# Two per-head norms of an RWKV-7 mixer, with their statistics kept once per head

### What does this kernel compute?

```python
kk = heads(k * k_k)
kk = kk / jnp.maximum(jnp.sqrt(jnp.sum(kk * kk, axis=-1, keepdims=True)), 1e-12)
...
_, y = lax.scan(step, s0, (...))          # the recurrence, fed with r, decay, k, v, kk, iclr
mean = jnp.mean(y, axis=-1, keepdims=True)
var = jnp.mean(jnp.square(y - mean), axis=-1, keepdims=True)
y = ((y - mean) * lax.rsqrt(var + RWKV_LN_EPS)).reshape(bsz, seq, W) * ln_w + ln_b
```

### What does the change do?

The sums of squares use every fourth column of `bones`, so that tile `j` writes 32 partitions of one column group: 16 partitions per head, 128x256 for all eight heads. Root, clamp and reciprocal work on these 256 columns. Then eight products with a broadcast column of `ident` copy one partition of each head to the 64 partitions of the head, into the same PSUM banks, in two steps that are separated by a wait for the first. The multiplies read the factors from PSUM. In the list of VectorE the first norm's clamp and reciprocal move ahead of the product of `RT`; in TensorE's list the gate's products follow the variance sums at once; ScalarE has a step between the second root and `ln`.

```diff
@@ -1503,16 +1503,16 @@
             e.wait_ge(*rw.a.at("rt", hf))
             e.tensor_copy(PCE[:, :, :], RT[:, :, 63::64]).then_inc(*rw.v.up(("pce", hf)))
             yield 0.5
+            e.wait_ge(*rw.a.at("rn", hf))
+            e.tensor_scalar(RN[:, 0, :], RN[:, 0, :], 1e-12, None, MAX).then_inc(*rw.v.up())
+            e.wait_ge(*rw.v.now())
+            e.reciprocal(RN[:, 0, :], RN[:, 0, :]).then_inc(*rw.v.up(("rn", hf)))
             e.wait_ge(*rw.v.at("pce", hf))
             e.tensor_tensor(RT[:, :, :], RT[:, :, :], rr, MUL).then_inc(*rw.v.up(("rt", hf)))
             yield
-            e.wait_ge(*rw.a.at("rn", hf))
-            e.tensor_scalar(RN, RN, 1e-12, None, MAX).then_inc(*rw.v.up())
-            e.wait_ge(*rw.v.now())
-            e.reciprocal(RN, RN).then_inc(*rw.v.up())
-            yield 0.5
-            e.wait_ge(*rw.v.now())
-            e.tensor_tensor(KK[:, :, :], KK[:, :, :], RN, MUL).then_inc(*rw.v.up(("kk", hf)))
+            yield 0.5
+            e.wait_ge(*rw.p.at("nb", hf))
+            e.tensor_tensor(KK[:, :, :], KK[:, :, :], two(4), MUL).then_inc(*rw.v.up(("kk", hf)))
             e.wait_ge(*rw.v.now())
             e.wait_ge(*rw.a.at("eld", hf))
             e.scalar_tensor_tensor(LD[:, :, :], LD[:, :, :], -1.0, KK[:, :, :], MUL, MUL).then_inc(*rw.v.up(("al", hf)))
@@ -1539,10 +1539,10 @@
             e.scalar_tensor_tensor(LD[:, :, :], two(4), -1.0 / 64, LD[:, :, :], MUL, ADD).then_inc(*rw.v.up(("centred", hf)))
             yield
             e.wait_ge(*rw.a.at("sd", hf))
-            e.reciprocal(IC[:, :, :], IC[:, :, :]).then_inc(*rw.v.up())
-            e.wait_ge(*rw.v.now())
-            e.tensor_tensor(LD[:, :, :], LD[:, :, :], IC[:, :, :], MUL).then_inc(*rw.v.up(("normed", hf)))
-            yield
+            e.reciprocal(IC[:, 0, :], IC[:, 0, :]).then_inc(*rw.v.up(("sd", hf)))
+            yield
+            e.wait_ge(*rw.p.at("vb", hf))
+            e.tensor_tensor(LD[:, :, :], LD[:, :, :], two(6), MUL).then_inc(*rw.v.up(("normed", hf)))
             e.wait_ge(*rw.a.at("ln", hf))
             e.tensor_tensor(rr, rr, LD[:, :, :], ADD).then_inc(*rw.v.up())
             e.wait_ge(*rw.v.now())
@@ -1634,7 +1634,7 @@
             e.activation(CC[:, :, :], CC[:, :, :], ACT.Exp, scale=-1.0).then_inc(*rw.a.up(("ec", hf)))
             yield 0.5
             e.wait_ge(*rw.p.at("n2", hf))
-            e.activation(RN, two(4), ACT.Sqrt).then_inc(*rw.a.up(("rn", hf)))
+            e.activation(RN[:, 0, :], PSUM[:, 4, 0:T], ACT.Sqrt).then_inc(*rw.a.up(("rn", hf)))
             yield 0.5
             yield
             yield 0.5
@@ -1652,12 +1652,12 @@
             e.activation(KK[:, :, :], LD[:, :, :], ACT.Square).then_inc(*rw.a.up(("vsq", hf)))
             yield
             e.wait_ge(*rw.p.at("var", hf))
-            e.activation(IC[:, :, :], two(6), ACT.Sqrt, bias=col("eps64"), scale=1.0 / 64).then_inc(*rw.a.up(("sd", hf)))
+            e.activation(IC[:, 0, :], PSUM[:, 6, 0:T], ACT.Sqrt, bias=col("eps64"), scale=1.0 / 64).then_inc(*rw.a.up(("sd", hf)))
+            yield
             e.wait_ge(*rw.v.at("normed", hf))
             for j in range(4):
                 x = e.activation(LD[:, j, :], LD[:, j, :], ACT.Identity, scale=col("ln_w", p0 + j), bias=col("ln_b", p0 + j))
             x.then_inc(*rw.a.up(("ln", hf)))
-            yield
             yield f"half{hf}"
 
         def pair_a(e, hf, tq):
@@ -1694,6 +1694,25 @@
             e.activation(LD[:, :, 128 * tq:128 * tq + 128].rearrange("p j (b t) -> p b j t", b=2), both_banks(tq, 1),
                          ACT.Copy).then_inc(*rw.a.up(("y1", *t.key)))
             yield 0.5
+
+        def head_sums(e, bank, src):
+            for j in range(4):
+                x = e.matmul(PSUM[32 * j:32 * j + 32, bank, 0:T], bones[:, 0::4], src[:, j, :], start=True, stop=True)
+            return x
+
+        def to_heads(e, bank, src, what):
+            for half in range(2):
+                if half:
+                    e.wait_ge(*rw.p.at(what, "left"))
+                for j in (half, 2 + half):
+                    r = slice(32 * j, 32 * j + 32)
+                    for q in range(2):
+                        at = 32 * j + 16 * q
+                        x = e.matmul(PSUM[64 * q:64 * q + 64, bank + j // 2, T * half:T * half + T], ident[r, at:at + 1].to_broadcast([32, 64]),
+                                     src[r, :], start=True, stop=True)
+                if half == 0:
+                    x.then_inc(*rw.p.up((what, "left")))
+            return x
 
         def half_p(e, hf):
             p0 = 4 * hf
@@ -1715,21 +1734,20 @@
             yield 0.5
             yield
             e.wait_ge(*rw.a.at("sq", hf))
-            for j in range(4):
-                x = e.matmul(two(4)[:, j, :], bones, SQR[:, j, :], start=True, stop=True)
-            x.then_inc(*rw.p.up(("n2", hf)))
-            yield 0.5
-            yield 0.5
-            yield 0.5
-            yield
-            yield 0.5
+            head_sums(e, 4, SQR).then_inc(*rw.p.up(("n2", hf)))
+            yield 0.5
+            yield 0.5
+            yield 0.5
+            yield
+            yield 0.5
+            e.wait_ge(*rw.v.at("rn", hf))
+            to_heads(e, 4, RN[:, 0, :], ("nb", hf)).then_inc(*rw.p.up(("nb", hf)))
             yield
             e.wait_ge(*rw.a.at("rrk", hf))
             for j in range(4):
                 x = e.matmul(two(6)[:, j, :], bones, U(p0 + j), start=True, stop=True)
             x.then_inc(*rw.p.up(("bo", hf)))
             yield
-            e.wait_ge(*rw.a.at("rn", hf))
             yield from alternate(pair_p(e, hf, 0), pair_p(e, hf, 1))
             pairs = [Pair(hf, 0), Pair(hf, 1)]
             states = [None, pairs[0].C[:, 0:T], SR[:, 0, :], SR[:, 1, :]]
@@ -1756,15 +1774,15 @@
             x.then_inc(*rw.p.up(("mu", hf)))
             yield
             e.wait_ge(*rw.a.at("vsq", hf))
-            for j in range(4):
-                x = e.matmul(two(6)[:, j, :], bones, KK[:, j, :], start=True, stop=True)
-            x.then_inc(*rw.p.up(("var", hf)))
-            yield
+            head_sums(e, 6, KK).then_inc(*rw.p.up(("var", hf)))
             e.wait_ge(*d_g2.at("half", hf))
             for j in range(4):
                 for k in range(2):
                     x = e.matmul(two(4)[:, j, :], G2[:, k, 128 * j:128 * j + 128], U(26 + k), start=k == 0, stop=k == 1)
             x.then_inc(*rw.p.up(("gate", hf)))
+            yield
+            e.wait_ge(*rw.v.at("sd", hf))
+            to_heads(e, 6, IC[:, 0, :], ("vb", hf)).then_inc(*rw.p.up(("vb", hf)))
             yield f"half{hf}"
 
         def cell(t, r, c):
```

### What did one profiled run look like?

The page is one execution under the profiler, slowest core; times in us unless marked ns, Lnnn a source line. Parts: engine busy times, 40 slices in busy tenths (PEclk is TensorE's granted clock), DMA queues, the critical chain, the costliest instruction groups (busy, mean ns, idle before and its releaser), DMA issues.

```text
span 3073.2 us, 52303 instructions
## 1 busy us (share of the span) xinstructions
PE 2982.8 (97%) x21930; PEld 2640.9 (86%) x21930; DVE 2095.6 (68%) x2868; ACT 1414.6 (46%) x1977; POOL 237.0 (8%) x201
## 2 busy tenths in 40 slices
PE   8999999999999999999999999999999999999998
PEld 7898888887888888888888899889877888888887
DVE  6485774744755687888878985565677666666666
ACT  5342452533544573544535554444335445444443
POOL 1100321110100110000000310010010000000002
PEclk9999999999999999999999999999999999999999
DMA  7554566756744668888888877755345565665564
GB/s 249 170 166 134 162 204 198 231 184 196 240 151 147 214 182 280 276 277 276 276 277 272 280 231 232 225 149 171 115 127 158 183 191 175 200 189 182 179 188 133
DMA packets 527580, 619.94 MB, mean 202 GB/s; under 512 B 19450, under 2 KB 443541, under 8 KB 525984
## 3 DMA queue, kind: packets, MB, share of 16 engines
q1 hardware_dynamic: 518672, 586.31, 61.6%
q0 software_dynamic: 3344, 23.78, 2.2%
q10 hardware_dynamic: 5328, 6.49, 0.6%
HBM read 608.12 MB, written 8.39 MB: 201 GB/s over the span
## 4 chain that ended last, share of the span: by engine, by line
PE 81%; DVE 5%; ACT 2%; issue 1%; DMA 1%; POOL 0%; ACTq 0%; POOLq 0%; DVEq 0%
PE psum L601 37%; PE psum L602 19%; PE psum L570 4%; PE psum L572 4%; PE psum L573 4%; PE psum L635 2%; PE psum L637 2%; PE psum L638 2%; DVE wlo L527 1%; PE psum L1820 1%; PE psum L702 1%; PE psum L2051 0%; PE psum L2273 0%; PE psum L2532 0%; PE psum L2033 0%
## 5 line engine op out<-in xcount | busy, mean ns | idle before, releaser
L520 ACT ACTIVATE whi<-wraw 128x1024 fp32r<-128x1024 f32 (+1 forms) x948 | 978.1, 1034 | 996.3 <-PE psum L602 692.9
L527 DVE TENSOR_TENSOR wlo<-wraw,whi 128x1024 fp32r<-128x1024 f32 (+1 forms) x948 | 1154.4, 1233 | 252.9 <-ACT whi L520 252.6
L601 PE MATMUL psum<-g,whi 128*128 128x512 f32 x2816 | 997.5, 396 | 10.8 <-DVE g L2572 4.1
L601 PE MATMUL psum<-h,whi 128*128 128x512 f32 x2240 | 792.2, 395 | 2.5 <-DVE wlo L527 1.5
L602 PE MATMUL psum<-g,wlo 128*128 128x256 f32 x2816 | 787.8, 280 | 0.0
L601 PEld LDWEIGHTS psum<-g,whi 128*128 128x128 f32 x2816 | 529.9, 188 | 139.4 <-issue 8.4
L602 PE MATMUL psum<-h,wlo 128*128 128x256 f32 x2240 | 634.5, 283 | 0.0
L602 PEld LDWEIGHTS psum<-g,wlo 128*128 128x128 f32 x2816 | 530.0, 188 | 0.5
L601 PEld LDWEIGHTS psum<-h,whi 128*128 128x128 f32 x2240 | 422.1, 188 | 100.7 <-DVE wlo L527 2.2
L602 PEld LDWEIGHTS psum<-h,wlo 128*128 128x128 f32 x2240 | 422.5, 189 | 0.2
L570 PE MATMUL psum<-h,whi 128*128 128x256 f32 x1040 | 304.8, 293 | 24.6 <-DVE h L954 13.7
(11 more groups left out here) (484 smaller groups left out, 3218.8 us busy)
## 6 DMA issues: line engine op xcount, KB each, us to landing
wraw<-in_ffn_w SPq DMA_DIRECT2D x256, 512.0 KB, 5.0
wraw<-in_w_in SPq DMA_DIRECT2D x204, 512.0 KB, 3.7
wraw<-in_ada_w SPq DMA_DIRECT2D x192, 512.0 KB, 4.3
wraw<-in_ffn_w_up SPq DMA_DIRECT2D x160, 512.0 KB, 3.6
wraw<-in_w_out SPq DMA_DIRECT2D x64, 512.0 KB, 3.6
wraw<-in_ffn_w_down SPq DMA_DIRECT2D x64, 512.0 KB, 4.3
wraw<-in_xattn_wk SPq DMA_DIRECT2D x32, 512.0 KB, 4.4
wraw<-in_xattn_wv SPq DMA_DIRECT2D x32, 512.0 KB, 5.5
```

What stands on the lines that cost most here:

```text
L520: e.activation(high(i), raw(i), ACT.Copy).then_inc(*hi.up(i))
L527: e.tensor_tensor(low(i), raw(i), high(i).bitcast(F32), SUB).then_inc(*lo.up(i))
L601: e.matmul(both_of(g, j), w_hi[:, kk, s:s + 128], X[:, k, :], start=k == 0, stop=False, skip_group_check=True)
```

### How long did it take before?

| | |
|---|---|
| time, median of 3 runs | 3074.02 us (3073.05 to 3077.04) |
| profiled execution | 3074.98 us, its span 3073.2 us |
| TensorE busy | 2982.8 us, 97% |
| VectorE busy | 2095.6 us, 68% |
| ScalarE busy | 1414.6 us, 46% |
| chain of waits, TensorE's share | 81%; VectorE 5%, ScalarE 2% |
| mean granted TensorE clock | 0.991 |
| HBM read | 608.12 MB at 201 GB/s |

### What did the forecast say?

The prediction took TensorE to set the pace: 4 us of its waits returned, 2 us of work added, so -2 us, from 3074 to 3072.0 us, with a range of 3066.0 to 3077.5 us.

### What happened to the run time?

Run time stayed within half a per cent, down by 0.26%.

| | before | after |
|---|---|---|
| time, median | 3075.27 us (9 runs, 3071.45 to 3078.95) | 3067.11 us (9 runs, 3063.81 to 3068.65) |
| profiled execution's span | 3073.2 us | 3065.9 us |
| TensorE busy | 2982.8 us | 2981.2 us |
| VectorE busy | 2095.6 us | 2074.5 us |
| ScalarE busy | 1414.6 us | 1411.7 us |

The ratio is 0.9974 with a 95% interval of 0.9966 to 0.9982: 8 us faster, between 5.5 and 10.5 us. VectorE lost 21 us of work, TensorE's busy time hardly moved.

A forecast was written before the change was run, and what follows sets the result against it.

The forecast's parts named there:

- Nearly all of VectorE's 20 us is hidden; only TensorE's real waits count: Around the norms, VectorE's savings, some 19 us from four reciprocals plus about one for the clamp, count only where TensorE waits.
- 5.2 us of waits, of which I take 4: TensorE's waits between 375 and 800 us: 2.5, 1.2 and 1.5 us behind the norms; 4 us expected back.
- 1.5 us behind the last norm may return: TensorE's 1.5 us wait behind the last norm, part of the 5.2 us of which an earlier norm may return most.
- In half 0 the keys are hardly 1 us earlier, and VectorE idles for the root: First norm, half 0: keys wait for a spread hardly 1 us before the old multiply; hence not all 5.2 us return.
- TensorE pays 2 us: Per norm: sums 1.2 us less, spread 1.2 us more, tile shape changes 0.5 us; about +0.5 us, +2 us in all.
- The way to the other side: Spread products don't overlap and new waits return no idle time: 2 us per norm, 8 in all, ending at 3082 us.
- Within 0.2%: Kernel time within 0.2% of before, chance 0.77; faster by over 0.2% had 0.15, slower by over 0.2% had 0.08.

The follow-up runs named there:

- VectorE's part alone: Kernel before with clamp and reciprocal of both norms on 256 columns instead of 1,024, nothing else; 3063.98 us, ratio 0.9973 against the kernel before.
- The second norm's part alone: Kernel before with the change made only for the second norm (group norm of the output), in both halves; 3074.94 us, ratio 1.0008 against the kernel before.

### Why the direction was right and the size too small

The main cause: TensorE sets the pace and could not go on behind the first norm of each half until VectorE had made the keys and their products. The change takes the reciprocal there from 6.55 to 1.75 us, and these waits are gone. With nothing but VectorE's clamps and reciprocals on 256 columns, their factors then read for all 1,024, the kernel was 8.3 us faster (ratio 0.9973), as much as the whole change (0.9974, 8 us). With the reciprocals' time put back into the change it was 5.5 us slower than the kernel before (1.0018).

- **"Nearly all of VectorE's 20 us is hidden; only TensorE's real waits count": right in kind, too strong in size.** 21 us of VectorE's work disappeared and 8 came out.
- **"5.2 us of waits, of which I take 4": the step that failed.** VectorE's part alone measured 8.3 us. Behind the first norms TensorE's named waits were 2.5 us for the product after the norm, 1.2 us for a split and, not counted by the prediction, 1.1 us for GpSimd's product, which hangs on the same keys: 4.8 us, all gone. The busy time of TensorE in the 30 and 45 us around them rose by 2.1 + 2.4 = 4.5 us. The change made for the first norm alone measured 6.8 us (ratio 0.9978), more than these waits. The clock may hold a part of the rest: behind the 2.2 us wait TensorE was granted 0.72 of its clock over 6 us, 1.7 us lost, and at this place it has 1.00 after the change. But a fall of the same size stands 18 us later there, so that a gain from the clock is not shown.
- **"1.5 us behind the last norm may return": it did not.** That wait is 1.3 us after the change. The second norm's part alone gave a ratio of 1.0008, no gain: in the change the multiply there waits 4.4 and 5.0 us for a spread that TensorE reaches in its turn. With only the reciprocal of that norm shortened and no spread, the wait was gone, the step from the centred to the gated output fell from 17 to 12 us and the kernel by 1.2 us (ratio 0.9996, interval 0.9987 to 1.0005), so there was little to be had.
- **"In half 0 the keys are hardly 1 us earlier, and VectorE idles for the root": half right.** VectorE did idle 3.4 us for the root, but the step from the exponential to the keys' product fell by 2.2 us in half 0 and by 5.3 us in half 1. With clamp and reciprocal back at their old place TensorE waited 1.5 us for the reciprocal, and the kernel was 5.2 us faster than before (ratio 0.9983) instead of 8; those two intervals overlap.
- **"TensorE pays 2 us": right.** The sums went from 1.73 to 0.60 us, about as far as was forecast; the spread costs 0.64 + 0.66 us; that is 0.2 us more a norm, 0.8 in all. The 0.5 us a norm for changes of tile shape had no row behind it. The traces show 0.2 us at each return from a group of narrow products to the full array (0.32 us for the first full product instead of 0.12), six times in all, 1.2 us. Together 2.0 us.
- **The way to the other side**, a spread that takes 3 us because its products don't overlap (8 us slower in all), did not happen: its eight products of 256 columns took 1.30 us.
- **The number.** The range, 3066.0 to 3077.5 us, held the measured 3067.11 us with 1.1 us to spare at its lower end, which is partly luck: the sum gave -2 us and -8 us was measured. "Within 0.2%" was called likeliest, and 0.26% faster was measured. Of the missing 6 us some 4 are returned time that was sized too small (8.3 us instead of 4), and the other 2 lie within the uncertainty of the two ratios.

The waits behind the first norms, 4.5 us returned less 2.0 paid, explain 2.5 us of the 8. With the 1.7 us of the clock it would be 4.2 us, but that term is not shown. With VectorE's part alone TensorE was busy 8.2 us more between 375 and 775 us than before, which matches its 8.3 us; there the 1.5 us behind the last norm came back too, and TensorE paid nothing. That VectorE's shorter work is the cause rests on two runs, the one with nothing but that and the one with its time put back; where in the changed kernel the rest came back, some 4 to 5.5 us of the 8 (1.3 to 3 us at the lower end of the interval), stays open.

### What carries over to other kernels?

When TensorE is the pace and another engine's long instruction is hidden in total, look for the few places where TensorE waits behind it, and add to each named wait the others that hang on the same tile (a third engine's product). On the side of the cost, count each return from narrow products to the full array. Look at the granted clock of the microseconds after it as well, but look for the same fall elsewhere in the new trace before you count it as gained. A shortcut that goes through TensorE's own list pays only where TensorE gets to it about when the factors are ready: the same trick gave 7 us at one norm and no gain at the other. The cheapest test of such a change is to shorten the suspected engine's instruction alone.

### What did the runs show of the hardware?

- A reciprocal on VectorE costs far more per column than a product: 6.55 us for 1,024 columns and 1.75 us for 256, against 1.22 us for a product of 1,024. That is 4.80 us for 768 columns, 6.25 ns a column. The Trainium skill, "VectorE: DVE Perf Modes", First, the fixed hardware budget, says that the reciprocal runs as an iterative divide with a repeat count, while an addition needs one of the pipe's eight slices; the trace agrees in kind, with 6.25 ns a column against about 1.2 ns for the product (1.22 us over 1,024 columns).
- Products in 32-column groups overlap for the most part, and so do those of 32 rows by 64 columns: four sums in 0.60 us instead of 1.73, four spreading products in 0.64 to 0.66 us.
- A return from products in groups (32 columns, or 32 rows by 64 columns) to products of the full array cost TensorE 0.2 us: the first full product took 0.32 us of its time, against 0.12 us behind another full product.
- A gap of 2.2 us in TensorE's work was followed by a stretch in which the granted clock was at its lower level for part of 6 us (0.72 on average, 1.7 us lost), and one of 2.06 us in the change's trace likewise. The same gap, 2.07 us, in the change with clamp and reciprocal at their old place in VectorE's list was followed by none (1.00 over the next 10 us). So the length of a gap alone did not decide it here.
